# A bidirectional gated DeltaNet layer on 8 cores: R^T built later, k's decay moved, the output gate split between POOL and DVE

**Profiler page.** The page is one execution under the profiler, slowest core; times in us unless marked ns, Lnnn a source line. Parts: engine busy times, 40 slices in busy tenths (PEclk is TensorE's granted clock), DMA queues, the critical chain, the costliest instruction groups (busy, mean ns, idle before and its releaser), DMA issues.

```text
span 1203.1 us, 21900 instructions; the slowest of 8 cores (1195.4 to 1203.1 us)
## 1 busy us (share of the span) xinstructions
PE 1047.9 (87%) x8001; PEld 547.4 (45%) x8134; DVE 623.0 (52%) x1087; ACT 493.7 (41%) x711; POOL 100.8 (8%) x210
## 2 busy tenths in 40 slices
PE   1399999999899678979888888889789999999996
PEld 0144444444444354646464554646344444444442
DVE  5411211123788476788787878787447531211123
ACT  3421111123898654647575665656310531111121
POOL 2100000000000111112020211111000000000000
PEclk9699999999999779989898989899999999999998
DMA  8998896452430315050524425040847267740002
GB/s 200 163 170 144 129 157 106 73 106 105 71 71 1 47 33 88 17 100 16 97 44 72 63 49 98 18 83 15 147 104 181 52 117 131 136 80 1 1 35 105
DMA packets 31879, 103.06 MB, mean 86 GB/s; under 512 B 5984, under 2 KB 15712, under 8 KB 24224
## 3 DMA queue, kind: packets, MB, share of 16 engines
q0 software_dynamic: 15840, 79.90, 40.1%
q1 hardware_dynamic: 15936, 21.76, 5.3%
HBM read 168.57 MB, written 12.58 MB: 151 GB/s over the span
## 4 chain that ended last, share of the span: by engine, by line
PE 67%; DVE 11%; ACT 9%; issue 8%; DMA 5%; SPq 0%; DVEq 0%; ACTq 0%; POOL 0%; another core or an unknown queue 0%; POOLq 0%
PE ps L404 25%; PE ps L446 13%; PE ps L583 10%; PE ps L759 2%; PE ps L805 2%; PE ps L389 2%; DMA t_ring<-w_ada 2%; PE ps L642 2%; DMA t_xT<-xT 2%; PE ps L650 2%; PE ps L631 1%; DVE t_scr L1243 1%; DMA sb<-t_arena 1%; ACT t_scr L901 1%; ACT t_arena L1005 1%
## 5 line engine op out<-in xcount | busy, mean ns | idle before, releaser
L404 PE MATMUL ps<-t_uT,t_ring 128*128 128x512 bf16 x1379 | 304.7, 381 | 7.8 <-ACT t_uT L863 5.7
L404 PEld LDWEIGHTS ps<-t_uT,t_ring 128*128 128x128 bf16 x1408 | 138.1, 98 | 173.1 <-issue 9.3
L583 PE MATMUL ps<-t_uT,t_ring 128*128 128x512 bf16 x668 | 176.7, 406 | 17.0 <-ACT t_arena L983 6.0
L1164 DVE TENSOR_TENSOR t_arena<-t_scrb,ps 128x1024 bf16<-128x1024 bf16 x38 | 46.4, 1221 | 218.4 <-PE ps L404 218.4
L446 PE MATMUL ps<-t_arena 128*128 128x512 bf16 x691 | 155.5, 379 | 0.9
L876 ACT ACTIVATE t_scrb<-ps 128x1024 bf16<-128x1024 f32 x38 | 38.9, 1023 | 222.6 <-PE ps L404 222.6
L823 ACT ACTIVATE t_scrb<-t_xT 128x512 bf16<-128x512 f32 x64 | 39.3, 627 | 180.5 <-DVE t_xT L1118 156.8
L583 PEld LDWEIGHTS ps<-t_uT,t_ring 128*128 128x128 bf16 x736 | 69.6, 102 | 93.6 <-issue 34.3
L1118 DVE SCALAR_TENSOR_TENSOR t_xT<-ps,t_modx,t_xT 128x512 f32<-128x512 f32 x48 | 36.0, 751 | 137.9 <-PE ps L446 124.7
L446 PEld LDWEIGHTS ps<-t_arena 128*128 128x128 bf16 x704 | 68.8, 98 | 82.5
L480 PE MATMUL ps<-t_uT,t_ring 128*128 128x512 bf16 x371 | 87.9, 384 | 2.0 <-ACT t_uT L836 1.1
(11 more groups left out here) (218 smaller groups left out, 1434.4 us busy)
## 6 DMA issues: line engine op xcount, KB each, us to landing
t_ring<-w_gu POOLq DMA_DIRECT2D x22, 1024.0 KB, 10.1
t_ring<-w_ada POOLq DMA_DIRECT2D x17, 1024.0 KB, 13.5
t_arena<-w_down POOLq DMA_DIRECT2D x16, 704.0 KB, 13.3
t_ring<-w_cxab POOLq DMA_DIRECT2D x8, 1024.0 KB, 17.8
t_ring<-w_qkv POOLq DMA_DIRECT2D x6, 1024.0 KB, 10.5
t_xT<-xT SPq DMA_DIRECT2D x8, 512.0 KB, 16.3
x_s<-t_xT SPq DMA_DIRECT2D x8, 512.0 KB, 2.6
t_ring<-w_zg POOLq DMA_DIRECT2D x8, 512.0 KB, 6.7
```

The source lines that it names most:

```text
L404: i = e.matmul(ps, lhsT=r[:, o:o + 128], rhs=uT[:, c, half * 512:(half + 1) * 512], start=(c == 0), stop=(c == 7))
L583: m_ = e.matmul(b, lhsT=r[:, part * 1024 + c * 128:part * 1024 + (c + 1) * 128], rhs=uT[:, c, cols], start=(c == 0), stop=(c == 7))
L1164: e.tensor_tensor(out=hT[:, ft, :], in0=scrb[ft % 2][:], in1=gu_pair(2 * ft + 1)[:], op=ALU.mult).then_inc(*hm.up((l, ft)))
```

**Old kernel.**

| what | value |
|---|---|
| time, median of 3 runs | 1205.61 us (1204.68 to 1206.20) |
| profiled execution, its own time | 1204.67 us |
| span in the profile (slowest core, core 2) | 1203.1 us |
| PE busy | 1047.9 us (87%) |
| DVE busy | 623.0 us (52%) |
| ACT busy | 493.7 us (41%) |
| POOL busy | 100.8 us (8%) |
| chain that ended last, by engine | PE 67%, DVE 11%, ACT 9%, issue 8%, DMA 5% |

**Computes.**

```python
tmat = lower + eye                       # lower: strict part of (k beta) k^T * decay
sol = triangular_solve(tmat, [v * beta, kb * exp(gc)])
u, w = sol[..., :dv], sol[..., dv:]
q_dec = q * exp(gc);  k_dec = k * exp(gc_last - gc)
def step(s, i):                          # scan over the chunks, forward and backward
    v_new = u_i - w_i @ s
    o_i = q_dec_i @ s + a_i @ v_new
    s = s * g_last_i + k_dec_i^T @ v_new
...
o = o_fwd + flip(o_bwd)
o = o * rsqrt(mean(o * o) + EPS) * dn_norm_w * silu(z)      # the norm and the gate
y_b = o @ dn_out_w
```

**Modification.** In y_hat the four products that make RT (one for each half and direction) go; first_rt makes RT with one product for each direction, ahead of Rm's two products for direction 0 and behind them for direction 1. PE's first use of RT waits for it. The two products that scale k by its decay go from the end of the trip to behind Rm and into the first merge level. ACT writes the inverse root to scr[0] instead of pst[3], so the next scan waits for ACT. POOL multiplies scr[0] by silu(z), behind its last copy of the trip, and DVE makes the gated output in one product of three factors. POOL's weight loads of the next trip stand behind this product.

```diff
 # PE
-                        if lv > 1:
-                            q.wait_ge(*rt_act.at((h, d, lv - 1)))
+                        q.wait_ge(*(rt_act.at((h, d, lv - 1)) if lv > 1 else ya_dve.at((h, d, "rt"))))
 # PE, scan_v(h, 0)
-                        q.wait_ge(*ho_dve.at((h - 1, "n")))
+                        q.wait_ge(*ho_act.at((h - 1, "rs")))
 # ACT, scan
-                        q.wait_ge(*ho_dve.at((h - 1, "n")))
+                        q.wait_ge(*ho_dve.at((h - 1, "og")))
 # ACT, out_rs
-                e.activation(out=ps[:], in_=ps[:], func=AF.Exp, scale=-0.5).then_inc(*ho_act.up((h, "rs")))
+                q.wait_ge(*cv_dve.at((min(h + 1, 7), "conv")))
+                e.activation(out=scr[0][:], in_=ps[:], func=AF.Exp, scale=-0.5).then_inc(*ho_act.up((h, "rs")))
 # DVE, fill C
+                    if h > 1:
+                        q.wait_ge(*ho_dve.at((h - 2, "og")))
 # DVE, k_decayed
+                q.wait_ge(*f_act.at((h, "T")))
+                if h >= 2:
+                    q.wait_ge(*sc_s.at((h - 2, 7)))
 # DVE, y_hat
-                for d in range(2):
-                    q.wait_ge(*ya_dve.at((h, d, g, "yh")))
-                    e.tensor_tensor(out=RT[d][:, t, :], in0=Yh[d][:, t, :], in1=over(merge[1 - d][0], 4), op=ALU.mult).then_inc(*ya_dve.up((h, d, g, "rt")))
+            def first_rt(h, d):
+                q.wait_ge(*ya_dve.at((h, d, 1, "yh")))
+                e.tensor_tensor(out=RT[d], in0=Yh[d], in1=over(merge[1 - d][0], 8), op=ALU.mult).then_inc(*ya_dve.up((h, d, "rt")))
 # DVE, merge_m
+                    if lv == 0 and d == 0:
+                        first_rt(h, 0)
 # DVE, out_norm
-                q.wait_ge(*ho_act.at((h, "rs")))
-                e.scalar_tensor_tensor(out=oacc[:], in0=oacc[:], scalar=cl[:, 0:1], in1=pst[3][:], op0=ALU.mult, op1=ALU.mult).then_inc(*ho_dve.up((h, "n")))
-                q.wait_ge(*ho_dve.at((h, "n")))
-                q.wait_ge(*(f_act.at((h + 1, "Z1")) if h < 7 else tl_act.at(0)))
-                e.tensor_tensor(out=kq[h][:, :, 0, :], in0=tiles8(oacc[:]), in1=tiles8(zs), op=ALU.mult).then_inc(*ho_dve.up((h, "og")))
+                q.wait_ge(*ho_pool.at(h))
+                e.scalar_tensor_tensor(out=kq[h][:, :, 0, :], in0=tiles8(oacc[:]), scalar=cl[:, 0:1], in1=tiles8(scr[0][:]), op0=ALU.mult, op1=ALU.mult).then_inc(*ho_dve.up((h, "og")))
 # DVE, the trip
                 merge_m(h, 0)
+                first_rt(h, 1)
+                k_decayed(h, 0)
                 for lv in range(1, 7):
                     merge_m(h, lv)
                     if h > 0:
                         scan_v(h - 1, lv + 1)
-                    if lv == 2:
+                    if lv == 1:
+                        k_decayed(h, 1)
+                    elif lv == 2:
                         decays(h)
 ...
                 w_out(h)
-                for d in range(2):
-                    k_decayed(h, d)
                 if h > 0:
                     out_norm(h - 1)
 # POOL
+            def z_normed(h):
+
+                q.wait_ge(*ho_act.at((h, "rs")))
+                q.wait_ge(*(f_act.at((h + 1, "Z1")) if h < 7 else tl_act.at(0)))
+                e.tensor_tensor(out=scr[0][:], in0=scr[0][:], in1=zs, op=ALU.mult).then_inc(*ho_pool.up(h))
 # POOL, end of the trip, and behind the loop
+                if h > 0:
+                    z_normed(h - 1)
+            load_to(chunk_of[("dn_out", 1)] + 1)
+            z_normed(7)
```

More of the change, by code:

```diff
@@ L287, in build_nc @@
             sig("scan_v_mm"), sig("scan_o_mm"), sig("scan_s_mm"), sig("v_new"), sig("o_by_act"), sig("o_by_dve"), sig("state"), sig("state_f32"))
-        ho_mm, ho_act, ho_dve = sig("out_norm_mm"), sig("out_norm_act"), sig("og")
+        ho_mm, ho_act, ho_pool, ho_dve = sig("out_norm_mm"), sig("out_norm_act"), sig("z_normed"), sig("og")
         yb_mm, mi_b = sig("y_b_mm"), sig("mix_b")
```

**Predicted.** DVE's stretch, not PE's 1.92 us wait, was taken to set the heads' boundaries. 1205.6 + 1.2 - 2.4 + 2.4 - 1.4 = 1205.4 us; with some loss by loads or PE's clock, 1206.0 us, range 1199.5 to 1213.0.

**Effect.** The edit cost 0.71% of the run time.

The changed kernel takes 1213.82 us (median of 4 runs, 1212.95 to 1214.96) against 1205.57 us of the kernel before, run beside it. The ratio is 1.0071 with a 95% interval of 1.0055 to 1.0087: about 8.6 us slower. The forecast was 1206.0 us with a range up to 1213.0, so the time lies just outside it, on the slower side.

The account below looks back on a forecast made before the run.

Parts of the forecast that it names:

- POOL's later weight loads should land in time; the tail hides the rest.: Loads issued behind POOL's new product: claimed to arrive in time, with the tail hiding the rest; no cost in the main sum.
- POOL's product at 2.1 us: POOL's new product of 1024 columns at each boundary: estimated 1.6 to 2.6 us, likeliest 2.1, from its copies of 256 columns.
- A boundary between two heads costs +0.2 us: Each head's boundary: 2.1 + 0.1 - 1.28 - 0.7 = +0.2 us (-0.3 to +0.7), over six boundaries +1.2 us.
- DVE's stretch: Head's boundary: DVE's unbroken work from the norm's second product to the scan's state sets the boundary, not PE's 1.92 us.
- the 0.7 us that the forecast gave to the two R^T products taken out of the stretch: At a head's boundary, the first half's two RT products leave DVE's work, 0.7 us less.
- Moving k's decay: Behind head 0, some 2.4 of ACT's 3.02 us wait regained; head 0's first merge product delayed 2.4 us, cancelling it.
- Heads 0 and 1 keep 0.7 us each from the fused R^T: Heads 0 and 1 each keep the 0.7 us of RT, -1.4 us in the sum.
- The strongest way to the slower side: At each boundary POOL takes 2.6 us or more and PE, idle longer, runs the next fills at a lower clock: 1213 us.

**Why the prediction was wrong, and where it was right.**

The main cause of the 8.6 us: the new product on POOL stands ahead of conv_out's weight loads in POOL's program, and POOL takes its instructions in order. Its product for head 6 can't start until ACT has the norm's root, so loads whose buffers were free at about 842 us left at 849.18 us. PE reached its first product with conv_out's weights, waited 6.53 us for the load, and then ran that product at a lower clock, 5.93 us instead of 3.61. With these loads, and dn_out's first behind them, put back ahead of the product, the changed kernel took 1.0002 of the time before (0.9991 to 1.0014); and the kernel before, with nothing changed but that its loads behind the loop were held back to about the same moment, took 1.0062 (1.0042 to 1.0082). The Trainium skill, page "PSUM — Partial Sum Buffer", section "Engine vs sequencer instructions", says that the queues of ScalarE, VectorE and GpSimd are strictly first in, first out. This trace agrees: the load left at 849.18 us, when the product that began at 847.11 us and lasted 2.12 us was ending.

Point by point:

- "POOL's later weight loads should land in time; the tail hides the rest." This is the step that failed: it put the wait for a late load at nothing, and on core 2 it cost 6.6 us, with 2.3 us more for the slower product behind it. The step held inside the trips, where POOL's loads left some 6 us later than before (575.98 us against 569.53, on the same core) and PE waited for none of them. Behind the loop the same order meets a load that PE needs about 11 us after the matmuls that sum head 6's squares, and the load, issued 6.7 us after them, took 10.55 us from issue to landing. The tail hid the late gated output, but not the late load.
- POOL's product at 2.1 us, likeliest, from 1.6 to 2.6: it took 2.12 us. The Trainium skill, page "GPSIMD Engine Reference", section 3.1, gives 4497 ns for an f32 tensor_tensor add of 2048 columns; half of it, an estimate of 2.25 us for 1024, is close to what this trace has for a product with one f32 and one bf16 factor. It calls DVE about twice as fast; here DVE took 1.23 us for the same product, 1.7 times as fast.
- A boundary between two heads costs +0.2 us, six cost +1.2 us, because DVE's stretch, not PE's 1.92 us of waiting, sets it. Six trips went from 327.7 to 328.0 us, +0.3 us. The mechanism was tested by making the product with silu(z) on DVE again, with conv_out's loads in their old place: each trip became 0.80 us shorter than with the product on POOL, as this stretch demands, and the kernel took 0.9956 of the time before (0.9941 to 0.9972). Against the kernel before, each trip is then 0.77 us shorter (323.1 us for six against 327.7); that is close to the 0.7 us that the forecast gave to the two R^T products taken out of the stretch, which no run tested alone.
- Moving k's decay: behind head 0 some 2.4 us regained, and 2.4 us lost inside head 0. Both were too large. From DVE's last copy for w to its first product of the next head, the trace went from 6.63 us (461.58 to 468.21) to 5.39 us (462.06 to 467.45), 1.2 us regained, since ACT then waited for PE. The second R^T product took 0.68 us, where half of the 2.4 us would be 1.2. From the start of PE's first merge matmuls to the first merge product it went from 3.5 us (429.13 to 432.67) to 5.1 us (427.89 to 433.01), 1.6 us lost. Together they still about cancel.
- Heads 0 and 1 keep 0.7 us each from the fused R^T. Not seen on core 2: from PE's first k k^T matmul of head 0 to head 0's norm both kernels take 100.9 us (414.6 to 515.5 and 413.5 to 514.4). In the kernel before all eight cores take 99.5 to 100.9 us; in the changed kernel six take 100.4 to 101.1 us, but cores 0 and 1 only 96.2 and 96.1. On core 0 the granted clock between 440 and 460 us was 1.00, on core 2 it was 0.76 and 0.83 in the two halves. Why it differs was not tested, and the kernel's time, that of its slowest core, doesn't show it.
- The strongest way to the slower side was put as a POOL product of 2.6 us or more and a lower clock in the fills at the boundaries, 1213 us. The size fits by luck, the place doesn't: POOL's product took 2.12 us, and the lower clock came in the tail, while PE waited for a late load. With the loads put back and the boundaries left as they are, the kernel takes 1.0002 of the time before.
- That this, about 1205.8 us, is almost the forecast 1206.0 us is partly luck too: the 2.4 us lost, the 2.4 us regained and the 1.4 us kept were all too large on core 2.

**What to carry to other kernels.**

An engine that issues loads is also a queue: an instruction with a late wait delays every load behind it, so look at what each such load is needed for, and at the end of a loop above all, where the distance to its first use is shorter than in the trips. Here the cure was to issue the loads whose buffers are free ahead of the waiting product. And a wait that is lifted from one engine is worth something only when the engine it really waited for gets shorter: PE's 1.92 us in front of scan_v became 0.65 us, and 1.69 us reappeared at PE's next scan matmuls that needed DVE.

**What was not expected of the hardware.**

A wait of 6.53 us on PE cost 2.3 us more afterwards, with the granted clock at 0.60 in the stretch where PE stood and at 0.62 in the next, where 16 matmuls took 5.93 instead of 3.61 us.

A state store of 64 KB in the tail took 11.82 us in the changed kernel, where the median of its kind in the same stretch is 1.6 us. Chain that ended last, changed kernel, core 2, 838 to 935 us:

```profile
866.51 0.33 SPq L1606
866.93 11.82 DMA sb<-t_arena
```

The DMA engines' share in these stretches is about 1.0, with conv_out's and dn_out's loads in flight. In the kernel before the same store took 13.16 us, so it is no part of the loss; that it queues behind the loads was not tested.

DVE made R^T over 128x1024 bf16 elements in 0.68 us where the scaling of k over as many took 1.22 us. One has a bf16 mask as its second factor, the other an f32 column spread over the row; which of these makes the difference was not tested.
